# Residual and mean moved into the stage before each norm, and products of the high parts first, in a four-layer decoder step

## The edit

- `project_out` and the v part of `peer` run their last three blocks with the feature tile as the outer loop, so that the PSUM banks are finished one after the other. VectorE adds each finished bank to x (`residual`), and sums pairs of tiles; TensorE makes the mean in the same stage from four products (`mean_of`). The norm at the start of the next stage begins with the subtraction.
- Centring and squaring go in steps of 1, 1, 2, 2 and 2 tiles.
- The first weight group of `project_in`, and the first three query blocks of `peer`, are multiplied by all high parts of x first; their products with the low parts follow. VectorE makes all scaled tiles before the low parts. The weights of the first group are split between the steps of the norm.
- The first three query blocks are split in `project_out`, on ScalarE and VectorE, into tiles that now live through the whole kernel.
- Three of four parts of the first weights of layer 0 are loaded in the stage that turns x. The wait for the bias row stands at the end of the first unit, before the bias product.

```diff
+STEPS = ((0, 1), (1, 2), (2, 4), (4, 6), (6, 8))
@@ the stage that turns x
+            for m in range(AHEAD):
+                sp.dma_start(ahead_slot(m), first_weights(0, m)).then_inc(first_weights_in, 16)
@@
+    def add_pair(e, y_scale, sample=None):
+        f = slice(2 * e, 2 * e + 2)
+        last = nc.vector.scalar_tensor_tensor(out=x_T[:, f, 0:PROMPT], in0=x_T[:, f, 0:PROMPT], scalar=ALPHA * y_scale,
+                                              in1=ps[:, e, :].rearrange("p (b t) -> p b t", b=2),
+                                              op0=ALU.mult, op1=ALU.add)
...
+    def residual(dve, s, y_scale, sample=lambda e: None):
+        for e in range(KT // 2):
+            dve.wait_ge(s.tile, e + 1)
+            add_pair(e, y_scale, sample(e)).then_inc(s.pair, 1)
+            if e in (1, 2):
...
+                nc.vector.tensor_tensor(x_sum[:], x_T[:, 0:2, :] if e == 1 else x_sum[:],
+                                        x_T[:, 2 * e:2 * e + 2, :], ALU.add).then_inc(s.sum, 1)
+
+    def mean_of(pe, s, bank):
+        pe.wait_ge(s.sum, 2)
+        for m in range(2):
+            nc.tensor.matmul(ps[:, bank, 0:T], mean_w[:], x_sum[:, m, :], start=(m == 0), stop=False)
+        pe.wait_ge(s.pair, KT // 2)
+        for k in (KT - 2, KT - 1):
+            nc.tensor.matmul(ps[:, bank, 0:T], mean_w[:], x_T[:, k, :], start=False, stop=(k == KT - 1))
@@ norm
-        def sums(pe, s, ahead):
-            keep_busy(7, 8)
-            for k in range(KT):
-                if k % 4 == 0:
-                    pe.wait_ge(s.n_sum, k // 4 + 1)
-                last = nc.tensor.matmul(ps[:, 5, 0:T], mean_w[:], x_T[:, k, :], start=(k == 0), stop=(k == KT - 1))
-            last.then_inc(s.n_mean, 1)
-            keep_busy(7, 10)
...
+        def sums(pe, s):
+            keep_busy(7, 16)
+            for m, (a, b) in enumerate(STEPS):
+                pe.wait_ge(s.n_sq, m + 1)
+                for k in range(a, b):
+                    last = nc.tensor.matmul(ps[:, 6, 0:T], mean_w[:], sq[:, k, :], start=(k == 0), stop=(k == KT - 1))
             last.then_inc(s.n_var, 1)
-            keep_busy(7, ahead)
+            keep_busy(7, 30)
@@ project_in, TensorE
-                if side and side.biases:
-                    pe.wait_ge(s.bias, side.biases)
+                together = units_through(0)
+                for k in range(KT):
+                    part_ready(0, 0, k)
+                    if nm:
+                        pe.wait_ge(s.n_hi, k + 1)
+                    for n in range(together):
+                        for e in (0, 2):
+                            product(n, k, e, k == 0 and e == 0, False)
+                for n in range(together):
+                    for k in range(KT):
+                        if nm and n == 0:
+                            pe.wait_ge(s.n_lo, k + 1)
+                        last = product(n, k, 1, False, k == KT - 1)
+                    last.then_inc(s.out, 1)
@@ project_in, ScalarE
-                    split(0, range(AHEAD))
+                    split(0, range(1))
                     nm.squares(act, s)
-                    split(0, range(AHEAD, PARTS))
+                    split(0, range(1, 2))
                     nm.deviation(act, s)
-                    nm.high(act, s)
+                    nm.high(act, s, range(4))
+                    split(0, range(2, 3))
+                    nm.high(act, s, range(4, 6))
+                    split(0, range(3, 4))
+                    nm.high(act, s, range(6, 8))
@@ project_in, VectorE
-                    nm.centre(dve, s, lambda: low(0, range(AHEAD)))
-                    low(0, range(AHEAD, PARTS))
-                    nm.scaled(dve, s)
+                    nm.centre(dve, s)
+                    low(0, range(2))
+                    nm.weighted(dve, s, range(6))
+                    low(0, range(2, 3))
+                    nm.weighted(dve, s, range(6, 8))
+                    low(0, range(3, 4))
+                    nm.low(dve, s)
@@ project_out
+                act.wait_ge(s.ahead, 16 * RING)
+                for n in range(RING):
+                    nc.scalar.activation(b_hi[:, n], raw[:, n], ACT.Copy, scale=U_SCALE).then_inc(s.q_hi, 1)
...
+                for n in range(RING):
+                    dve.wait_ge(s.q_hi, n + 1)
+                    nc.vector.scalar_tensor_tensor(out=b_lo[:, n].rearrange("p k e -> p (k e)"),
...
+                residual(dve, s, W_SCALE, lambda e: ps[:, 4 + e, 0:2 * SAMPLE])
...
+                for f in range(KT):
+                    for k in range(kt - LAST, kt):
+                        if f == 0:
+                            parts_ready(k)
+                        last = products(k, f)
+                    if f % 2:
+                        last.then_inc(s.tile, 1)
+                mean_of(pe, s, 0)
@@ peer, TensorE
+                def first_blocks():
+                    for k in range(KT):
+                        pe.wait_ge(s.n_hi, k + 1)
+                        for n in range(RING):
+                            for bb in (b_hi, b_lo):
+                                nc.tensor.matmul(ps[:, q_bank(n), 0:T], bb[:, n, k, :], x_hi[:, k, :],
+                                                 start=(k == 0 and bb is b_hi), stop=False)
+                    for n in range(RING):
+                        for k in range(KT):
+                            if n == 0:
+                                pe.wait_ge(s.n_lo, k + 1)
+                            last = nc.tensor.matmul(ps[:, q_bank(n), 0:T], b_hi[:, n, k, :], x_lo[:, k, :],
+                                                    start=False, stop=(k == KT - 1))
+                        last.then_inc(s.blk, 1)
...
+                def last_blocks():
+                    for f in range(KT):
+                        for n in range(total - RING, total):
+                            if f == 0:
+                                v_ready(n)
+                            last = v_products(n, f)
+                        if f % 2:
+                            last.then_inc(s.tile, 1)
...
+                sample_rows()
+                last_blocks()
+                mean_of(pe, s, 5)
@@ peer, VectorE
-                nm.scaled(dve, s)
+                nm.weighted(dve, s, range(KT))
+                nm.low(dve, s)
+                low(RING)
+                low(RING + 1)
...
+                residual(dve, s, V_SCALE * G_SCALE)
```

More of the change, by code:

```diff
@@ L58 @@
 Side = namedtuple("Side", "signals load mask biases scalar vector tensor store")
-Norm = namedtuple("Norm", "centre scaled squares deviation high sums offset")
-NORM_SIGNALS = ("n_sum", "n_mean", "n_cen", "n_sq", "n_var", "n_std", "n_rs", "n_w", "n_hi", "n_lo", "n_x")
+Norm = namedtuple("Norm", "centre weighted low squares deviation high sums offset")
+STEPS = ((0, 1), (1, 2), (2, 4), (4, 6), (6, 8))
+NORM_SIGNALS = ("n_cen", "n_sq", "n_var", "n_std", "n_rs", "n_w", "n_hi", "n_lo", "n_x")
 def ret_log_decay():
@@ L163, in build, with ahead_slot, first_weights @@
     y_eps = sb("y_eps", [128, 2])
+    x_sum = sb("x_sum", [128, 2, T])
+    b_parts = sb("b_parts", [128, 2, RING, KT, 128], F16)
+    b_hi, b_lo = b_parts[:, 0], b_parts[:, 1]
+    lent_parts = b_parts[:].rearrange("p m r k e -> p (m r k e)").bitcast(F32)
+    first_weights_in = nc.alloc_semaphore("first_weights_in")
     x_spill = nc.dram_tensor("x_spill", [128, KT, T], F32, kind="Internal").ap()
     h_dram = nc.dram_tensor("h_dram", [128, NK, SAMPLE], F32, kind="Internal").ap()
+    def ahead_slot(m):
+        return raw[:, m].rearrange("p k n -> p (k n)").rearrange("p (k n) -> p k n", n=GROUP)
+    def first_weights(layer, m):
+        w, col = ((io["sgu_w_in"], D), (io["ret_w_in"], 0), (io["gla_w_in"], 0))[layer % 3]
+        return w[layer // 3][256 * m:256 * m + 256, col:col + GROUP].rearrange("(k p) n -> p k n", p=128)
     with ExitStack() as start_ctx, phase("loaded", "ln", "tp", "tp_used", "hi") as (block, s):
@@ L227, in keep_busy, with norm @@
             nc.tensor.matmul(ps[:, bank, 0:256], lhs, rhs, start=True, stop=True)
-    def norm(layer, which, y_scale, sq, sd):
+    def add_pair(e, y_scale, sample=None):
[3 more added lines that the diff above has]
+                                              op0=ALU.mult, op1=ALU.add)
+        if sample is not None:
+            last = nc.vector.scalar_tensor_tensor(out=x_T[:, f, PROMPT:T], in0=x_T[:, f, PROMPT:T],
+                                                  scalar=ALPHA * y_scale,
+                                                  in1=sample.rearrange("p (b t) -> p b t", b=2),
+                                                  op0=ALU.mult, op1=ALU.add)
+        return last
+    def residual(dve, s, y_scale, sample=lambda e: None):
[3 more added lines that the diff above has]
+            if e in (1, 2):
+                dve.wait_ge(s.pair, e + 1)
+                if e == 2:
+                    dve.wait_ge(s.sum, 1)
+                nc.vector.tensor_tensor(x_sum[:], x_T[:, 0:2, :] if e == 1 else x_sum[:],
```

(171 more changed lines are left out.)

71 lines of the change are left out of this document (39 added, 32 removed).

## The computation

```python
for i in range(DEPTH):
    h = mixer[i % 3](x, ...)                       # ends in  ... @ w_out
    x = layer_norm(DN_ALPHA * x + h, ln_g[i, 0], ln_b[i, 0])
    f = peer(x, w_q[i], keys_a[i], keys_b[i], u[i], v[i])   # q = x @ w_q; top-16; gelu(u x); sum of v rows
    x = layer_norm(DN_ALPHA * x + f, ln_g[i, 1], ln_b[i, 1])

def layer_norm(x, g, b):
    mu = x.mean(-1, keepdims=True)
    var = square(x - mu).mean(-1, keepdims=True)
    return (x - mu) * rsqrt(var + EPS) * g + b
```

## The kernel as it stood

| | |
|---|---|
| median of 3 runs | 4479.37 us (4469.6 to 4479.43) |
| the profiled execution | 4469.53 us |
| its span | 4467.8 us, 86777 instructions |
| TensorE (PE) busy | 4311.1 us, 96% |
| VectorE (DVE) busy | 3169.2 us, 71% |
| ScalarE (ACT) busy | 2411.0 us, 54% |
| GpSimd (POOL) busy | 1821.9 us, 41% |
| HBM read | 813.67 MB; 193 GB/s over the span with the writes |

### Profiler output for the unedited kernel

One profiled execution on the slowest core, in us unless ns is written; L12 is line 12 of the kernel. 1 busy time (PEld: TensorE's weight loads), 2 busy tenths in 40 slices (PEclk: granted clock), 3 DMA queues, 4 the chain that ended last, 5 costly groups with the idle time before them and its releaser, 6 DMA issues. The chain is left out here.

```text
span 4467.8 us, 86777 instructions
## 1 busy us (share of the span) xinstructions
PE 4311.1 (96%) x34731; PEld 3307.0 (74%) x34731; DVE 3169.2 (71%) x5834; ACT 2411.0 (54%) x4087; POOL 1821.9 (41%) x998
## 2 busy tenths in 40 slices
PE   7999999999989999999995899999999999999999
PEld 4777778886537777788864567777888667777887
DVE  3596677886364976768855479576887479576886
ACT  3577555554205776555543277655555277655554
POOL 0365336723002663358300056433751156433751
PEclk9999999999999999999997899999999999999999
DMA  3445458984284554478940345445896245445895
GB/s 122 128 164 169 146 168 283 323 303 165 99 301 121 168 174 151 152 251 309 337 161 25 119 141 170 157 151 199 301 328 234 96 138 171 160 152 197 295 334 198
DMA packets 337588, 866.79 MB, mean 194 GB/s; under 512 B 39747, under 2 KB 117396, under 8 KB 336164
## 3 DMA queue, kind: packets, MB, share of 16 engines
q1 hardware_dynamic: 287526, 710.09, 47.1%
q0 software_dynamic: 45056, 134.38, 8.5%
q10 hardware_dynamic: 4608, 16.78, 0.9%
HBM read 813.67 MB, written 47.45 MB: 193 GB/s over the span
## 5 line engine op out<-in xcount | busy, mean ns | idle before, releaser
L1717 POOL TENSOR_TENSOR b_lo<-raw,b_hi 128x1024 f16<-128x1024 f32 x360 | 821.8, 2283 | 1384.7 <-ACT b_hi L1581 1384.6
L1729 PE MATMUL ps<-x_hi,b_hi 128*128 128x320 f16 x4608 | 1272.3, 300 | 13.7 <-DVE x_lo L268 13.7
L1730 PE MATMUL ps<-x_lo,b_hi 128*128 128x320 f16 x4608 | 1272.5, 300 | 0.0
L1746 PE MATMUL ps<-w_hi,b_hi 128*128 128x256 f16 x4096 | 1116.5, 273 | 0.0
L1746 PE MATMUL ps<-w_lo,b_hi 128*128 128x256 f16 x4096 | 1116.5, 273 | 0.0
L1746 PE MATMUL ps<-w_hi,b_lo 128*128 128x256 f16 x4096 | 1116.5, 273 | 0.0
L1824 DVE SCALAR_TENSOR_TENSOR b_lo<-raw,b_hi 128x1024 f16<-128x1024 f32 x456 | 574.5, 1260 | 298.6 <-ACT b_hi L1583 297.9
L1583 ACT ACTIVATE b_hi<-raw 128x1024 f16<-128x1024 f32 x456 | 482.8, 1059 | 472.4 <-PE ps L1746 464.7
L1733 PE MATMUL ps<-x_hi,b_lo 128*128 128x320 f16 x4608 | 724.1, 300 | 0.0
L1729 PEld LDWEIGHTS ps<-x_hi,b_hi 128*128 128x128 f16 x4608 | 450.8, 98 | 198.0 <-DVE x_lo L268 18.1
L1733 PEld LDWEIGHTS ps<-x_hi,b_lo 128*128 128x128 f16 x4608 | 452.6, 98 | 177.5
(11 more groups left out here) (302 smaller groups left out, 7005.0 us busy)
## 6 DMA issues: line engine op xcount, KB each, us to landing
raw<-in_peer_uT SPq DMA_DIRECT2D x384, 512.0 KB
raw<-in_peer_v SPq DMA_DIRECT2D x384, 512.0 KB
extra<-in_peer_uT SPq DMA_DIRECT2D x128, 512.0 KB
extra<-in_peer_v SPq DMA_DIRECT2D x128, 512.0 KB
raw<-in_peer_w_q SPq DMA_DIRECT2D x48, 512.0 KB, 8.3
w_in<-in_ret_w_in SPq DMA_DIRECT2D x45, 512.0 KB, 5.2
h_dram<-stage ACTq DMA_DIRECT2D x32, 512.0 KB, 2.9
s_in<-in_state_ret SPq DMA_DIRECT2D x32, 512.0 KB, 6.6
```

The lines of the kernel that those rows point to most:

```text
L1717: nc.gpsimd.tensor_tensor(b_lo[:, p], raws[n % RAW], b_hi[:, p], ALU.subtract).then_inc(s.lo_pool, 1)
L1729: nc.tensor.matmul(dst, b_hi[:, p, k, :], x_hi[:, k, :], start=(k == 0), stop=False)
L1730: nc.tensor.matmul(dst, b_hi[:, p, k, :], x_lo[:, k, :], start=False, stop=False)
L1746: last = nc.tensor.matmul(ps[:, f // 2, 256 * (f % 2):256 * (f % 2) + 256], vv[:, p, f, :], ww[:, c % RING, :], start=(begin and m == 0 an ...
```

## Measured

The kernel now needs 1.4% less time.

The changed kernel takes 4408.63 us (4406.78 to 4427.43, 4 runs) where the kernel before took 4474.49 us (4468.14 to 4479.43, 4 runs). The ratio is 0.9863, with a 95% interval of 0.9832 to 0.9894: 66 us faster, inside the forecast range. The two profiled executions are 60.9 us apart.

The account below looks back on a forecast made before the run. The kernel was taken as bound by TensorE, 96% busy. Gains of 24 us behind experts, 32 behind mixers, 4 at the last norm and 6 in layer 0 sum to about 66 us: 4412 us, range 4395 to 4440.

Parts of the forecast that it names:

- 24 us behind experts: At three stages after experts: 8 us each from earlier centring, earlier variance sums and earlier, gap-free first products; 24 us.
- 32 behind mixers: At four stages after mixers: 8 us each from earlier centring, variance and first query blocks without x_lo waits; 32 us.
- 4 at the last norm: At the kernel's last norm: a gain of about 4 us.
- 6 in layer 0: Layer 0's start: early weight parts and a bias row no longer holding the first product save 6 of 10.0 us.
- Residual and mean under the last blocks: After an expert stage: last product to mean subtraction falls from 9.0 to about 4.4 us, giving 4.6 us.
- its own terms, 2.3, 1.15 and 0.6 us: Left after an expert stage's last product: four mean multiplications 2.3 us, stage boundary 1.15, reordered last blocks some 0.6.
- Variance sums 0.7 us sooner: At the norms: finer first steps of centring start the variance sums some 0.7 us sooner.
- First products of the high part behind mixers: After mixers: first query blocks lose x_lo waits, 13.7 us over four stages, plus an earlier start.
- The case for slower: At eight norms: weight splitting and query blocks' low parts delay residual and high parts about 10 us each; 4495 us, chance 0.03.

## Looking back

### Why the prediction was right, and which of its terms were off

The main cause of the measured 66 us (4474.49 to 4408.63) is the one that was forecast: TensorE stood still, or multiplied filler, for less time around the eight norms. Between the two profiled executions, 60.1 of 60.9 us lie in the stages of the norms. Two parts carry most of it, each shown by putting it alone back in the changed kernel. With the residual and the mean at the start of the next stage the kernel took 4450.52 us, and its stages were 23.2 us longer. With the first query blocks behind a mixer in their old order, each tile of x waiting for its low f16 part, it took 4436.62 us, and its stages were 24.4 us longer. The other 12 us or so were not put back alone: by the rows some 7 are the order of the first products behind experts, and 5 a higher clock in the mean there.

The forecast added 24 us behind experts, 32 behind mixers, 4 at the last norm and 6 in layer 0 to 66 us. The traces have 18.5, 39.1 and 2.5 us, and 0.3 us at the end of layer 0's mixer. The mechanism was right; that the total came within 4 us of the measured time is in part luck, since errors of its terms cancelled.

- **Residual and mean under the last blocks: right.** The forecast was that 9.0 us from the last product to the subtraction of the mean behind experts become 4.4 (its own terms, 2.3, 1.15 and 0.6 us, add to 4.1). Counted from the last product's start, 9.32 became 3.56, and 7.18 became 3.29 behind mixers. Of the 5.76 us behind experts, 1.7 did not come back when the residual was put back: in the profiled execution of the kernel before the clock was at 0.72 in the mean there, and at 1.00 in all the others. The reordered last expert blocks cost 0.67 us a layer (836.89 to 837.57), as estimated (0.6).
- **Variance sums 0.7 us sooner: wrong.** Behind experts, the time from the subtraction to the reciprocal of the root grew from 6.82 to 8.14 us, because the long wait for the mean had hidden ScalarE's preparation. The wait gone, ScalarE converts a weight part and loads a function table while the first tile is already centred:

```profile
1005.65 1.06 ACT L499 ACTIVATE w_hi<-raw 128x1024 f16<-128x1024 f32 x1 [12.08 <-PEq L135]
1006.73 1.28 ACT L313 ACT_TABLE_LOAD   x1
1008.02 0.20 ACT L313 ACTIVATE warm<-eps 128x1 f32<-128x1 f32 x1
1008.13 2.69 ACT L316 ACTIVATE b_parts<-x_T 128x320 f32<-128x320 f32 x5
```

  VectorE began centring at 1005.67, so squares could have begun some 1.9 us before 1008.13. With the residual put back, the table was ready before the mean and the same steps took 6.6 us. Behind the mixers of layers 0 and 3 a table load comes first too (7.04 us). Behind those of layers 1 and 2 there is none, and the 16 filler products seem to take the gain: in layer 1 they hold TensorE from 1382.58 until the variance starts at 1384.32, though the first square started at 1383.10. No run tried fewer of them. The Trainium skill (ScalarE: Activation LUTs, section "What ACT_TABLE_LOAD costs") gives about 1283 ns for such a load and a drain of about 1380 ns more; the trace agrees on the first with 1.28 us, and shows no drain, since the load starts 0.02 us behind the instruction before it and the next one 0.01 us behind the load.
- **First products of the high part behind mixers: under-sized.** The forecast gave some 8 us a stage in all, 32 us over four; the traces have 39.1. Before the subtraction a stage gained 3.9 us (forecast 3), in the variance nothing (0.7), in the first products and their earlier start 6.0 (4.3). The sum had counted waits, and not that the waits bring the clock down: in the kernel before, TensorE ran at 1.2 GHz for 6.8 us in each of these stages, after idling for 0.4 to 1.8 us at a time. Filler products in those waits alone kept it at 2.4 GHz and made the first 72 products of the stage 1.3 to 1.8 us shorter (15.1 to 13.35 us in layer 1); the new order brings them to 9.79 us.
- **Behind experts: over-sized.** Forecast 24 us, measured 18.5. The late squares took 1.3 us of each stage, where 0.7 were to be won. For the first products and their earlier start 2.7 us were forecast; layers 0 and 1 gave 3.4. At the start of layer 3 they came out as 0.3: the first product left 1.2 us sooner, and the products themselves lost 0.9. There the three token tiles are interleaved for each feature tile, and every change between a 128-wide and a 64-wide stationary operand costs (see below). Before, the waits for low parts had cost the first unit there only 0.9 us (24 products over 5.85 us, against 4.98 for the next 24), so there was little to win.
- **Layer 0: the gain was real at the start, and the profile does not show it at the end.** The forecast 6 us are there at the first product (20.24 in place of 26.41; with the first weights fetched late again, 24.00). When layer 0's mixer ends, the two profiled executions are 0.3 us apart, because the changed one ran the gating products (the mixer's products between `project_in` and `project_out`) at a mean clock of 0.70 and the one before at 1.00:

```profile
87.80:107.60 19.80, 19.80 (x81) 12.96 (x79) 3.41 (x7) 0.53 (x1) 0.00 (x0) 0.70 0.00 1
```

  The change is not needed for that: another program with the same work up to there, the kernel before with filler added further on, ran them at 0.66. The Trainium skill (TensorE: Matmul & The Clock Gate, section "Part 1: The HAM clock gate (the "warmup" mystery)") says that one and the same kernel shows different numbers of slow matmuls at its start from run to run; these executions differ in the same way, some 95 us into the kernel. With that late fetch the median was 4415.66 us at a ratio of 0.9867 against 0.9863, so the runs cannot prove these few microseconds; the traces show them at the first product alone.
- **The case for slower did not come up.** Splitting weights between the steps of the norm, and the query blocks ahead of the residual, was to delay the residual and the high parts by 10 us. On VectorE the last residual bank is added 0.3 us after the last product starts (1002.42 against 1002.11), and the three conversions of query blocks were done 7 us before that point behind the mixer of layer 1. From the reciprocal to the first product, which now waits for a high part, the stages are 0.9 to 1.2 us shorter.

What stays open is why the clock falls in the mean behind experts in the kernel before (1.6 us in each of three stages) and does not with filler added elsewhere, or in the changed kernel with the residual put back. TensorE's work there is the same in all three.

### What to carry to other kernels

Where a norm stands between two stages of products, take the reduction into the stage that makes its input, bank by bank, and begin the next stage with whatever product needs the fewest steps of the norm; here the two gave about 24 us each over the stages of eight norms and of four. When a wait is removed, look at what other engines did under it: a table load of 1.28 us and a conversion of 1.06 us came onto the path. Count waits of TensorE as more than their length when the clock falls behind them, and compare stage by stage, since between two executions of the same work the clock moved the end of layer 0's mixer by 5 us.

### What the runs showed of the hardware that was not expected

- Filler in short waits matters: with idles of 0.4 to 0.5 us between pairs of products, behind one of 1.8 us, the clock fell to 1.2 GHz for 6.8 us in all four stages behind mixers; with filler in both kinds of wait it stayed at 2.4 GHz in all four of the profiled execution. Which of the two kinds counts was not separated.
- At the lower clock a chain that waits for another engine loses less than the clock alone would say: 6.8 us at 1.2 GHz cost 1.3 to 1.8 us and not 3.4, because the waits shrank (from 0.48 to 0.21 us) as the products grew.
- Products of 512 columns follow each other at 0.215 us with stationary operands of one width; at a change from 128 to 64 wide the next start comes 0.31 us later, then 0.24, and 0.31 at the change back. In layer 3, after the change (start, duration, operand shape):

```profile
3403.09 0.38 PE L451 MATMUL ps<-w_hi,x_hi 128*128 128x512 f16 x1
3403.30 0.38 PE L451 MATMUL ps<-w_lo,x_hi 128*128 128x512 f16 x1
3403.61 0.40 PE L451 MATMUL ps<-w_hi,x_hi 128*64 128x512 f16 x1
3403.85 0.38 PE L451 MATMUL ps<-w_lo,x_hi 128*64 128x512 f16 x1
3404.16 0.39 PE L451 MATMUL ps<-w_hi,x_hi 128*128 128x512 f16 x1
```

  That is about 0.2 us for each feature tile, and by this estimate 1.7 us over eight.
